# Queries gated ahead of the group sums, weight halves behind the exponentials, and banks of its own for the last key's root

## The chip, the cores and the metric

The kernel runs on the 8 cores of one Trainium2 chip. No core talks to another. Each computes 128 of the 1024 output rows and recomputes for itself what it needs of the earlier rows. The time is that of the slowest core, in microseconds (us) of the device. A core has a matrix engine (TensorE), a vector engine (VectorE), a scalar engine (ScalarE), a general engine (GpSimd) and a queue engine (SyncE). Each takes its own instructions strictly in the order in which the program lists them, and waits where an instruction asks for the count of a semaphore.

## The reference

Two layers over x (1024 x 1024, f32). Cut to what matters here:

```python
# layer 0: convolution module, output projection, residual, gated embedding -> h
k, v = split(rmsnorm(h, kv_norm_g) @ w_kv)           # shared keys and values
k = rope_partial(rmsnorm(k per head, k_norm_g))      # 16 heads of 64
# layer 1
proj = rmsnorm(h) @ w_in_b                           # queries of 3 groups, and a gate
for g, (window, dil) in enumerate(((128, 1), (512, 4), (2048, 16))):
    q = rope_partial(rmsnorm(proj[group g] per head, q_norm_g[g]))
    o[g], lse[g] = dilated_attention(q, k, v, window // dil, dil)
o = sum over g of softmax(lse over g)[g] * o[g]
h = h + (o * silu(gate)) @ w_out_b                   # then the gated embedding, output
```

Merging the groups by their softmax denominators is the same as one softmax over the scores of all three groups, and so the kernel does it: one exponential over 1280 scores per query and head, after which the parts of the row that belong to the same keys are added up.

## The kernel before, in words

All matrix products of the first layer and the projections run in three passes (high x high, low x high, high x low) over operands split into a high and a low half. The weights come as 512 KB blocks of 128 x 1024. A raw block lands in one of three buffers (`W_raw`), ScalarE copies it to the high half (`W_hi`, line 951, four buffers), GpSimd subtracts the two for the low half (`W_lo`, line 481), and only then may the matmuls of the block start. A raw buffer is free again when the low half of its block is made, so block n is fetched when the low half of block n-3 is done; a buffer of halves is free when the matmuls of block n-4 are done.

The last stage but one makes the shared keys, eight pairs of heads (`PAIRS`), one gemm each, and with them the first query projections. For key m ScalarE copies the accumulator with the gain (line 1310) and squares it (line 1313), VectorE adds eps (`key_eps`, line 1612), TensorE sums over the head (`key_stat`, line 622), ScalarE takes the logarithm from the banks `STAT` and the exponential into `r_k` (lines 1328, 1333), and VectorE turns the key in five steps (`rotate`, lines 1717 to 1729). Step 0 multiplies by the root, 1 and 3 by cosine and sine, 2 is a shuffle, 4 an add.

The attention follows, in 16 slots s, one per head; a pair of heads has an even and an odd slot. In slot s

- TensorE makes the scores of head s in three matmuls (line 831); in an odd slot it then turns the queries of the next pair (`turn_queries`, line 820) and weighs the values of the pair before (line 853); it transposes the probabilities of head s-1 (`turn_probs`, line 843), in an even slot the gates too (line 862), and projects half of the queries two pairs on (`project`, line 794, two weight blocks).
- VectorE takes the masked maxima of the three groups (line 1662, three instructions, each with a read of its accumulator), then adds up the groups (`add_groups`, lines 1671, 1674, 1676), scales the gates and gates the output in odd slots (lines 1686, 1695), and in even slots does the next pair's queries (`query`, lines 1629 to 1648: root sums, rotation, and the gate `sg` last). `KEY_STEPS` says in which slot a step of the last two keys is done.
- ScalarE prepares the next pair's query in even slots (lines 1247 to 1258), copies the turned queries in odd ones (line 1281), does the exponentials (line 1290) and copies the transposed probabilities (line 1297) and gates (line 1303). Ahead of the exponentials it makes the high halves of two weight blocks (`query_weights_hi`), which the projection of the next slot uses.

The engines' order is that of the written program; nothing plans it. In slots 12 to 15 the first parts of the output projection follow (line 871), then the embedding gate and the output.

## Time and profile before

| | us |
|---|---|
| median of the 3 runs shown (1040.36 to 1102.63) | 1046.82 |
| the profiled execution, its time | 1040.4 |
| its span on the slowest core, core 3 | 1038.6 |
| spans of the 8 cores | 1033.0 to 1038.6 |

| engine, core 3 | busy, share of the span |
|---|---|
| TensorE | 997.4 us, 96% |
| VectorE | 734.3 us, 71% |
| GpSimd | 617.0 us, 59% |
| ScalarE | 469.1 us, 45% |

The shares are means over stages that have different limits, and a matmul is counted busy while it stands in the pipeline. The stage that the change touches runs from about 866 us to 978.6 us of the span; there TensorE is busy 89% of the time and its granted clock is 0.94 of full speed on the mean. After it come 60.0 us with a granted clock of 1.00. The line numbers are those of the kernel before.

### The profile page before, as it was taken

To read this page: it belongs to the slowest core of one execution; us is meant where nothing else is said; L and a number is where in the kernel's file an instruction comes from. 1 tells how busy PE (TensorE), PEld (TensorE's weight loads), DVE (VectorE), ACT (ScalarE), POOL (GpSimd) and SP (SyncE) were. 2 spreads that over 40 slices of the span, in tenths; PEclk is the share of its full clock that TensorE was granted. 3 is DMA by queue.
4 is the path that set the end of the run, shared out by engine and by line. 5 is a ranking of instruction groups with operands and counts; after the bars stand their busy time and mean duration, and the time that the engine had idled before them with its cause. 6 is when DMAs were issued, how large, how long until landed. Compare 5 with 4: busy or idle time off the path is not lost.

```text
span 1038.6 us, 12772 instructions; the slowest of 8 cores (1033.0 to 1038.6 us)
## 1 busy us (share of the span) xinstructions
PE 997.4 (96%) x4918; PEld 848.0 (82%) x4918; DVE 734.3 (71%) x881; ACT 469.1 (45%) x622; POOL 617.0 (59%) x345
## 2 busy tenths in 40 slices
PE   7999999999999999899999999899999998898998
PEld 6787888788788888899889999899779996666553
DVE  5986999999999999996893113777110787777631
ACT  7466555456555464526540003333213446565532
POOL 1058889888889889867685455455443357555100
PEclk9999999999999999999999999999999999899999
DMA  8312111111121121266672222212211143434360
GB/s 250 111 41 76 55 54 68 41 57 59 42 75 41 41 75 41 89 184 183 198 206 74 82 61 61 61 62 72 68 65 44 58 115 110 142 114 129 129 219 38
DMA packets 29004, 95.90 MB, mean 92 GB/s; under 512 B 3472, under 2 KB 3984, under 8 KB 28944
## 3 DMA queue, kind: packets, MB, share of 16 engines
q1 hardware_dynamic: 22752, 79.43, 24.3%
q10 hardware_dynamic: 6192, 15.67, 5.0%
q8 instruction: 39, 0.64, 0.2%
q14 instruction: 21, 0.17, 0.1%
HBM read 88.79 MB, written 6.29 MB: 92 GB/s over the span
## 4 chain that ended last, share of the span: by engine, by line
PE 38%; DVE 35%; POOL 11%; issue 8%; ACT 4%; DMA 3%; DVEq 0%; SPq 0%; POOLq 0%; ACTq 0%
PE psum L601 21%; DVE psum L1505 21%; POOL part L514 7%; PE psum L758 6%; POOL W_lo L481 3%; PE psum L871 3%; PE psum L853 2%; PE psum L794 2%; DMA sin<-z_dram 2%; DVE prob L1671 1%; PE psum L831 1%; DVE prob L1662 1%; PE psum L622 1%; DVE Y L1509 1%; DMA W_raw<-in_w 1%
## 5 line engine op out<-in xcount | busy, mean ns | idle before, releaser
L481 POOL TENSOR_TENSOR W_lo<-W_raw,W_hi 128x1024 fp32r<-128x1024 f32 x117 | 300.1, 2571 | 166.9 <-ACT W_hi L951 164.4
L601 PE MATMUL psum<-U,W_hi 128*128 128x512 f32 (+1 forms) x1536 | 380.6, 370 | 12.9 <-DVE W_lo L1432 3.7
L1505 DVE SCALAR_TENSOR_TENSOR psum<-glu,vecs,psum 128x720 f32<-128x720 f32 x351 | 341.4, 973 | 19.9 <-issue 7.8
L601 PEld LDWEIGHTS psum<-U,W_hi 128*128 128x128 f32 x1536 | 278.4, 189 | 58.1 <-issue 5.6
L514 POOL TENSOR_TENSOR part<-part,prod 128x720 f32<-128x720 f32 x112 | 195.6, 1746 | 58.1 <-ACT prod L1041 47.2
L601 PE MATMUL psum<-U,W_lo 128*128 128x512 f32 (+1 forms) x768 | 220.0, 368 | 0.0
L601 PEld LDWEIGHTS psum<-U,W_lo 128*128 128x128 f32 x768 | 141.5, 189 | 20.3
L601 PE MATMUL psum<-UK,W_hi 128*128 128x352 f32 x512 | 117.0, 330 | 8.9 <-DVE UK L1401 3.1
L1041 ACT ACTIVATE prod<-glu,vecs 128x720 f32<-128x720 f32 x112 | 97.4, 891 | 46.6 <-POOL part L514 46.6
L601 PEld LDWEIGHTS psum<-UK,W_hi 128*128 128x128 f32 x512 | 88.8, 192 | 12.4 <-DVE YR L1542 4.2
L601 PE MATMUL psum<-UK,W_lo 128*128 128x352 f32 x384 | 95.0, 329 | 0.0
L951 ACT ACTIVATE W_hi<-W_raw 128x1024 fp32r<-128x1024 f32 x91 | 93.7, 1048 | 2.8 <-DMA W_raw<-in_w 2.8
L490 POOL TENSOR_TENSOR zero<-zero 128x1 f32<-128x1 f32 x31 | 7.8, 251 | 119.9 <-PE psum L601 86.7
L601 PEld LDWEIGHTS psum<-UK,W_lo 128*128 128x128 f32 x384 | 68.6, 193 | 0.0
L1049 ACT ACTIVATE psum<-part 128x720 f32<-128x720 f32 x15 | 11.6, 776 | 124.9 <-DVE Y L1509 88.9
L601 PE MATMUL psum<-YR,W_hi 128*128 128x352 f32 x256 | 63.3, 329 | 0.0
L1571 DVE TENSOR_TENSOR H<-H,psum 128x704 f32<-128x704 f32 x8 | 7.0, 887 | 74.7 <-PE psum L601 74.6
L1612 DVE TENSOR_TENSOR k_square<-k_square,SIG 128x704 f32<-128x704 f32 x8 | 9.0, 1126 | 54.9 <-ACT k_square L1313 54.9
L601 PEld LDWEIGHTS psum<-YR,W_hi 128*128 128x128 f32 x256 | 45.7, 193 | 0.0
L1671 DVE TENSOR_TENSOR prob<-prob 128x384 f32<-128x384 f32 x16 | 22.8, 1426 | 25.6 <-ACT prob L1290 25.6
L831 PE MATMUL psum<-keys,qT 64*128 64x384 f32 (+1 forms) x96 | 38.6, 535 | 1.0 <-ACT r_k L1328 1.0
L758 PE MATMUL psum<-W_hi,V_hi 128*128 128x512 f32 (+1 forms) x96 | 37.8, 394 | 0.0
(193 smaller groups left out, 1421.7 us busy)
## 6 DMA issues: line engine op xcount, KB each, us to landing
W_raw<-in_w SPq DMA_DIRECT2D x122, 512.0 KB, 4.0
W<-in_w SPq DMA_DIRECT2D x18, 512.0 KB, 4.8
z_dram<-TMP ACTq DMA_DIRECT2D x16, 352.0 KB, 3.9
XF<-in_xT SPq DMA_DIRECT2D x7, 512.0 KB, 12.2
H<-in_xkT ACTq DMA_DIRECT2D x8, 352.0 KB, 5.8
cos<-z_dram ACTq DMA_DIRECT2D x6, 352.0 KB, 4.8
sin<-z_dram ACTq DMA_DIRECT2D x6, 352.0 KB, 5.4
H<-z_dram ACTq DMA_DIRECT2D x4, 352.0 KB, 9.4
```

Source lines behind the costliest of these rows:

```text
L481: pool.tensor_tensor(W_lo[:, n % PARTS, :], W_raw[:, n % RAWS, :], W_hi[:, n % PARTS, :].bitcast(F32), ALU.subtract).then_inc(w_split, 1)
L514: pool.tensor_tensor(part[:, c % 2, :], part[:, c % 2, :], prod[:, g % 2, :], ALU.add).then_inc(part_add, 1)
L601: last = pe.matmul(acc[:, to:to + n_cols], w[:, n % PARTS, cols], xs, start=start and j == 0, stop=stop and j == 2)
L758: last = pe.matmul(bank(V_BANKS[t])[0:tn, :], x[:, k, t0:t0 + tn], w[:, n % PARTS, cols], start=k == 0 and j == 0, stop=k == KT - 1 and j ...
L794: last = pe.matmul(QP[pair % 2], x[:, k, :], w[:, n % PARTS, cols], start=k == 0 and i == 0, stop=k == KT - 1 and i == 2)
L831: pe.matmul(SC[g], qT[rows, pair % 2, g, :], ks, start=True, stop=True, skip_group_check=True).then_inc(sc_ready, 1)
L853: last = pe.matmul(PVO, v_tile(t)[0:tn, pair * P:(pair + 1) * P], probT[0:tn, :, t * P:(t + 1) * P], start=t == 0, stop=t == TILES - 1, sk ...
L871: last = pe.matmul(accs[h], x, W1[:, n % SLOTS1, h * BANK:(h + 1) * BANK], start=start, stop=stop, skip_group_check=True)
L951: act.activation(W_hi[:, n % PARTS, :], W_raw[:, n % RAWS, :], ACT.Copy).then_inc(w_hi_act, 1)
L1041: act.activation(prod[:, g % 2, :], tap(c % 2, k), ACT.Copy, scale=vec(V_CW + c * TAPS + k)).then_inc(prod_ready, 1)
L1505: dve.scalar_tensor_tensor(out=CONV, in0=src, scalar=vec(V_CW + c * TAPS + j), in1=CONV, op0=ALU.mult, op1=ALU.add).then_inc(conv_step, 1)
L1671: dve.tensor_tensor(pr[:, MID:G2W], pr[:, MID:G2W], pr[:, G2W + NEAR:MASKS], ALU.add).then_inc(p_step, 1)
```

## The change

It moves work in the order of four engines and gives one value another place. No instruction is added or taken away; the number of them is the same on each engine.

- ScalarE: `query_weights_hi(s + 1)` stands behind `exps(s)`, and so ahead of the copies of the turned probabilities, where it stood ahead of `exps(s)`.
- VectorE: in even slots `query` stands between `maxima` and `add_groups`. Step 0 of the last key but one moves from ahead of slot 0 into slot 0, its other steps to slots 1 to 4.
- The last key's statistic goes to banks 4 and 5 (`LAST_STAT`) and its root to the buffer `k_square` (`LAST_ROOT`), so ScalarE's logarithm no longer waits for the key step that reads `r_k`. Its sum with eps stands ahead of the first `query`.
- TensorE: the last key's statistic comes before the first `turn_queries`; the eight transposes of H come behind the scores of slot 0, and ScalarE's copy of them behind the exponentials of slot 0. The scores of slot 0 wait for seven logarithms, not eight.

```diff
-KEY_STEPS = {0: (PAIRS - 2, 1), 1: (PAIRS - 2, 2), 2: (PAIRS - 2, 3), 3: (PAIRS - 2, 4),
-             5: (PAIRS - 1, 0), 6: (PAIRS - 1, 1), 7: (PAIRS - 1, 2), 8: (PAIRS - 1, 3), 9: (PAIRS - 1, 4)}
+KEY_STEPS = {s: (PAIRS - 2 + s // 5, (s % 5,)) for s in range(10)}
...
+        LAST_STAT = two(K_ACC[PAIRS - 1])
+        LAST_ROOT = k_square
...
-                add_stat(blk[:, :], halves(k_square[:, :]), STAT, True, True, k_stat)
+                add_stat(blk[:, :], halves(k_square[:, :]), LAST_STAT if m == PAIRS - 1 else STAT, True, True, k_stat)
...
+            key_stat(PAIRS - 1)
             turn_queries(0)
-
-            pe.wait_ge(k_sq, PAIRS)
-            for k in range(KT):
-                last = pe.transpose(bank(4, 2)[:, k * P:(k + 1) * P], queries(H[:, k, :]), ident[:, :])
-            last.then_inc(hq_turned, 1)
-            key_stat(PAIRS - 1)
             project(1, 3, 4)
 
-            pe.wait_ge(k_log, PAIRS)
+            pe.wait_ge(k_log, PAIRS - 1)
...
                 scores(s)
+                if s == 0:
+                    pe.wait_ge(k_log, PAIRS)
+                    for k in range(KT):
+                        last = pe.transpose(bank(4, 2)[:, k * P:(k + 1) * P], queries(H[:, k, :]), ident[:, :])
+                    last.then_inc(hq_turned, 1)
...
                 if m == PAIRS - 1:
-                    query_copy(0)
                     query_weights_hi(0)
 
-                    query_log(0)
+                root = LAST_ROOT if m == PAIRS - 1 else r_k
                 act.wait_ge(k_stat, m + 1)
-                if m:
+                if 0 < m < PAIRS - 1:
                     act.wait_ge(k_step, 4 * (m - 1) + 1)
                 tables(LOG_EXP)
-                act.activation(halves(r_k[:, :]), STAT, ACT.Ln).then_inc(k_log, 1)
+                act.activation(halves(root[:, :]), LAST_STAT if m == PAIRS - 1 else STAT, ACT.Ln).then_inc(k_log, 1)
                 if m == PAIRS - 1:
+                    query_copy(0)
+                    query_log(0)
                     query_exp(0)
...
-            act.wait_ge(hq_turned, 1)
-            act.activation(hq[:, :], bank(4, 2), ACT.Copy).then_inc(hq_ready, 1)
             for s in range(HEADS):
                 pair, hh = s // 2, s % 2
                 if hh == 0:
                     if pair + 1 < PAIRS:
                         query(pair + 1)
-                    query_weights_hi(s + 1)
-                else:
-                    query_weights_hi(s + 1)
-                    if pair + 1 < PAIRS:
-                        query_copy(pair + 1)
+                elif pair + 1 < PAIRS:
+                    query_copy(pair + 1)
                 exps(s)
+                if s == 0:
+                    act.wait_ge(hq_turned, 1)
+                    act.activation(hq[:, :], bank(4, 2), ACT.Copy).then_inc(hq_ready, 1)
+                query_weights_hi(s + 1)
                 if s:
                     copy_turned(s - 1)
...
-                        if m + 1 < PAIRS:
+                        if m + 1 < PAIRS - 1:
                             key_eps(m + 1)
-                        dve.tensor_tensor(turned_k[:, :], gained[m % 2][:, :], r_k[:, :], ALU.mult).then_inc(k_step, 1)
+                        root = LAST_ROOT if m == PAIRS - 1 else r_k
+                        dve.tensor_tensor(turned_k[:, :], gained[m % 2][:, :], root[:, :], ALU.mult).then_inc(k_step, 1)
...
             for m in range(PAIRS - 2):
                 rotate(m)
+            key_eps(PAIRS - 1)
             query(0)
-            rotate(PAIRS - 2, [0])
 
             for s in range(HEADS):
                 maxima(s)
+                if s % 2 == 0 and s // 2 + 1 < PAIRS:
+                    query(s // 2 + 1)
                 add_groups(s)
                 if s % 2:
                     gate_scale(s // 2)
                     if s >= 3:
                         output(s // 2 - 1)
-                if s % 2 == 0 and s // 2 + 1 < PAIRS:
-                    query(s // 2 + 1)
                 if s in KEY_STEPS:
-                    rotate(KEY_STEPS[s][0], [KEY_STEPS[s][1]])
+                    rotate(*KEY_STEPS[s])
```

VectorE in slot 2, before, from the last maximum on (`prob` holds a head's probabilities, `r` the query's root sums, `sg` its gate):

```order
L1662 ISA prob,small<-psum,masks,small,r_77 128x512
L1671 TENSOR_TENSOR prob<-prob 128x384
L1674 RECIPROCAL linv<-small 128x1
L1676 TENSOR_TENSOR prob<-prob 128x192
L1629 TENSOR_REDUCE r_77<-qsq 128x6
L1635 TENSOR_TENSOR rope_b<-psum,gsin 128x96
L1637 TENSOR_TENSOR qtok<-psum,qgain 128x6x48
L1640 TENSOR_TENSOR psum<-psum,gcos 128x6x16
L1643 TENSOR_TENSOR qtok<-psum,rope_b 128x6x16
L1648 TENSOR_TENSOR sg<-psum,gsig 128x128
L1726 TENSOR_TENSOR shuf<-shuf,sin 128x704
```

And in the changed kernel:

```order
L1663 ISA prob,small<-psum,masks,small,r_77 128x512
L1630 TENSOR_REDUCE r_77<-qsq 128x6
L1636 TENSOR_TENSOR rope_b<-psum,gsin 128x96
L1638 TENSOR_TENSOR qtok<-psum,qgain 128x6x48
L1641 TENSOR_TENSOR psum<-psum,gcos 128x6x16
L1644 TENSOR_TENSOR qtok<-psum,rope_b 128x6x16
L1649 TENSOR_TENSOR sg<-psum,gsig 128x128
L1672 TENSOR_TENSOR prob<-prob 128x384
L1675 RECIPROCAL linv<-small 128x1
L1677 TENSOR_TENSOR prob<-prob 128x192
L1725 STREAM_SHUFFLE shuf<-turned_k 128x704
```

The six instructions of the query went ahead of the three of the group sums; the key step behind them is an earlier one than before, the shuffle.

ScalarE in slot 2, before: the query's preparation, then what stands around the exponentials (`prob`):

```order
L1247 ACTIVATE qsq<-psum 128x384
L1252 ACTIVATE gsig<-psum 128x128
L1255 ACTIVATE gsig<-gsig,eps_d 128x128
L1258 ACTIVATE gsig<-gsig 128x128
L951 ACTIVATE W_hi<-W_raw 128x1024 x2
L1290 ACTIVATE prob,small<-prob,small 128x1280
L1297 ACTIVATE probT<-psum 128x768
```

In the changed kernel:

```order
L1248 ACTIVATE qsq<-psum 128x384
L1253 ACTIVATE gsig<-psum 128x128
L1256 ACTIVATE gsig<-gsig,eps_d 128x128
L1259 ACTIVATE gsig<-gsig 128x128
L1291 ACTIVATE prob,small<-prob,small 128x1280
L952 ACTIVATE W_hi<-W_raw 128x1024 x2
L1298 ACTIVATE probT<-psum 128x768
```

The two high halves went behind the exponentials, and with that ahead of the copy to `probT`.

TensorE at the start of the attention, before (the last projection block of pair 1 is shown by its first matmul):

```order
L820 MATMUL psum<-ident,qtok 128x128 x3
L885 MATMUL psum<-ident,H 128x128 x8
L622 MATMUL psum<-k_square,blk 128x352 x2
L794 MATMUL psum<-W_hi,u_hi 128x512
L831 MATMUL psum<-keys,qT 128x384 x2
L831 MATMUL psum<-keys,qT 128x512
```

In the changed kernel:

```order
L623 MATMUL psum<-k_square,blk 128x352 x2
L821 MATMUL psum<-ident,qtok 128x128 x3
L795 MATMUL psum<-W_hi,u_hi 128x512
L832 MATMUL psum<-keys,qT 128x384 x2
L832 MATMUL psum<-keys,qT 128x512
L896 MATMUL psum<-ident,H 128x128 x8
```

The statistic (`k_square,blk`) went ahead of the turned queries, the transposes of H behind the first scores.

## Rows read from the trace of the kernel before

**Rows 1.** The chain of waits, slot 4: start, length, what.
```profile
915.54 2.68 DVE prob L1671
```

**Rows 2.** Waits of TensorE, 867 us to the end: total, times, longest.
```profile
PE psum L820 <- DVE sg L1648: 10.3, 7, 3.2
```

**Rows 3.** TensorE in order of time, slots 5 and 6: start, length.
```profile
916.56 2.41 PE L831 MATMUL psum<-keys,qT 64*128 64x384 f32 x6
920.32 0.55 PE L820 MATMUL psum<-ident,qtok 128*128 128x128 f32 x3 [1.35 <-DVE sg L1648]
920.71 2.32 PE L853 MATMUL psum<-probT,v_many 128*128 128x256 f32 x10
...
923.59 0.87 PE L843 MATMUL psum<-ident,prob 128*128 128x128 f32 x6
...
927.18 2.41 PE L831 MATMUL psum<-keys,qT 64*128 64x384 f32 x6
...
933.24 2.41 PE L831 MATMUL psum<-keys,qT 64*128 64x384 f32 x6
...
978.56 2.41 PE L831 MATMUL psum<-keys,qT 64*128 64x384 f32 x6
```

**Rows 4.** VectorE in order of time, slots 4 and 12.
```profile
915.54 2.68 DVE L1671 TENSOR_TENSOR prob<-prob 128x384 f32<-128x384 f32 x1 [1.52 <-ACT prob L1290]
...
918.53 0.55 DVE L1629 TENSOR_REDUCE r<-qsq 128x6 f32<-128x384 f32 x1
...
920.19 0.61 DVE L1662 CUSTOM_DVE_ANT_0 prob<-psum,masks,r 128x384 f32<-128x384 f32 x1
...
983.59 0.56 DVE L1671 TENSOR_TENSOR prob<-prob 128x384 f32<-128x384 f32 x1 [1.52 <-ACT prob L1290]
...
984.45 0.55 DVE L1629 TENSOR_REDUCE r<-qsq 128x6 f32<-128x384 f32 x1
```

**Rows 5.** ScalarE in order of time, slot 4.
```profile
911.96 1.99 ACT L951 ACTIVATE W_hi<-W_raw 128x1024 fp32r<-128x1024 f32 x2
914.05 1.37 ACT L1290 ACTIVATE prob<-prob,small 128x1280 f32<-128x1280 f32 x1
```

**Rows 6.** GpSimd in order of time, slot 4.
```profile
913.07 4.73 POOL L481 TENSOR_TENSOR W_lo<-W_raw,W_hi 128x1024 fp32r<-128x1024 f32 x2 [5.66 <-ACT W_hi L951]
```

**Rows 7.** Line L1720, a key step, 850 to 960 us: ns min/median/max.
```profile
L1720 DVE TENSOR_TENSOR keys<-turned_k,cos x4: 882/1927/2973, 849.3 to 936.9; 128x704 f32<-128x704 f32 x4
```

**Rows 8.** Raw weight blocks from 870 to 960 us.
```profile
DMA to landing us min/median/max: 3.4/3.6/4.4
```

**Rows 9.** TensorE at the start of the attention stage.
```profile
868.57 1.04 PE L885 MATMUL psum<-ident,H 128*128 128x128 f32 x8
870.86 1.45 PE L622 MATMUL psum<-k_square,blk 128*128 128x352 f32 x4 [1.25 <-DVE k_square L1612]
...
874.68 2.41 PE L831 MATMUL psum<-keys,qT 64*128 64x384 f32 x6 [0.99 <-ACT r_k L1328]
...
880.02 2.41 PE L831 MATMUL psum<-keys,qT 64*128 64x384 f32 x6
885.66 0.90 PE L820 MATMUL psum<-ident,qtok 128*128 128x128 f32 x3 [3.23 <-DVE sg L1648]
```

**Rows 10.** VectorE there.
```profile
868.05 2.76 DVE L1612 TENSOR_TENSOR k_square<-k_square,SIG 128x704 f32<-128x704 f32 x1
```

**Rows 11.** GpSimd there.
```profile
867.69 2.37 POOL L481 TENSOR_TENSOR W_lo<-W_raw,W_hi 128x1024 fp32r<-128x1024 f32 x1 [2.89 <-ACT W_hi L951]
870.28 5.71 POOL L481 TENSOR_TENSOR W_lo<-W_raw,W_hi 128x1024 fp32r<-128x1024 f32 x2 [0.22 <-ACT W_hi L951]
```

**Rows 12.** Window of slots 1 and 2: length, busy PE to POOL, granted clock, DMA.
```profile
885.70:902.10 16.40, 15.12 (x52) 10.30 (x52) 12.28 (x30) 10.43 (x19) 9.68 (x4) 0.81 0.46 140
```

**Rows 13.** Cores.
```profile
core 1: 1036.4 us, clock 0.990
```

**Rows 14.** Line L1676, the second add: ns min/median/max.
```profile
L1676 DVE TENSOR_TENSOR prob<-prob x16: 357/359/2383, 881.6 to 1003.1; 128x192 f32<-128x192 f32 x16
```

More of the change, by code:

```diff
@@ L1332, in _ @@
                 tables(LOG_EXP)
-                act.activation(halves(r_k[:, :]), halves(r_k[:, :]), ACT.Exp, scale=-0.5).then_inc(k_root, 1)
-            act.wait_ge(hq_turned, 1)
-            act.activation(hq[:, :], bank(4, 2), ACT.Copy).then_inc(hq_ready, 1)
+                act.activation(halves(root[:, :]), halves(root[:, :]), ACT.Exp, scale=-0.5).then_inc(k_root, 1)
             for s in range(HEADS):
```

## The prediction

> **What bounds the kernel now.** I read the cores first, then the chain of waits, then TensorE's waits in the attention stage, and last each engine's order of time there. The stage begins when the last root of the keys is made (about 868 us) and runs to the first matmul of slot 12 (slot s is head s) at 978.56 [rows 3]. What follows is 60.0 us to the span's end of 1038.6, and there TensorE hardly waits. The change touches nothing before 866 us.
>
> In the stage, TensorE waits for VectorE before it turns the queries, 10.3 us in 7 waits [rows 2]. One odd slot shows it: scores at 916.56, done 2.35 us later, then 1.35 us idle until the turn at 920.32 [rows 3]. The chain goes back from that turn over the query work (from 918.53) to the first sum of groups, L1671, which takes 2.68 us at 915.54 [rows 1, 4]. At 983.59 the same instruction takes 0.56 us [rows 4]. The difference lies at GpSimd: two low halves of weights run from 913.07 for 4.73 us [rows 6], because ScalarE made the high halves at 911.96, ahead of the exponentials at 914.05 [rows 5]. The second low half starts at 915.43, the sum arrives at 915.54 and stands until it ends at 917.8. So two things are late in each pair: the sum waits for GpSimd, and the query is queued behind the sum.
>
> **The steady pair.** Both parts of the change hit this. On VectorE the query now stands between the maxima and the sums, where VectorE idles for the exponentials anyway (the maxima end as the exponentials start at 914.05, the sum started at 915.54 [rows 4, 5]). A query takes 918.53 to 920.19, 1.66 us [rows 4], so the gate is ready at 915.7, and TensorE wants it at 918.91: the wait of 1.35 us is gone, with 3 us to spare. On ScalarE the high halves now start 1.36 us after the exponentials do, and the low halves 1.11 us behind those (911.96 to 913.07 [rows 5, 6]), so 2.47 us after the exponentials start. In an odd slot the sums begin 1.49 us after that start and have issued their last add 0.6 us later; in an even slot they begin at 1.66 and issue the last at 2.25. Both are ahead of GpSimd, the even one by 0.2 us only. The three sum instructions then take 0.86 us (983.59 to 984.45 [rows 4]) instead of 3.0.
>
> TensorE's own work for a pair is 916.56 to 933.24 less the wait, 16.68 - 1.35 = 15.33 us [rows 3]. The five pairs from scores(2) to scores(12) then take 76.7 us.
>
> Can the others keep 15.33? VectorE: from even exponentials at E the sums end at E+2.5, and the key step behind them (two inputs in the state buffer; 2.97 us where a low half was in its way, 0.88 without [rows 7]) meets the first low half and waits for its end at E+4.85, ends at E+5.65; maxima 2.45 us; the odd slot is the same: one loop is 16.2 us, and 14.6 or less where the step is the shuffle, which I take as free of the wait. VectorE so falls behind by up to 1 us, and TensorE needs it 3.7 us later (the sums of an odd slot end at t+14.0, t being the even scores; their transposes are at t+17.7). GpSimd: the odd slot's second low half ends at about t+19.7 and is used at t+19.9. That is the closest meeting. ScalarE: the copies of turned probabilities and gates now stand behind two high halves (2.0 us) and end at t+8.0, or 9.0 when VectorE is 1 us late; TensorE wants them at t+8.8. I allow 0.8 us in all for these.
>
> I cost the moved high halves at nothing else: the raw block arrives 3.4 to 4.4 us after its issue [rows 8], and it is issued when the low half three blocks before it is done, 7 us or more before its use; only in slot 1 does it come 0.7 us late, ahead of nothing urgent.
>
> **The start.** Now the query of pair 0 stands before the last key's sum with eps, which takes 2.76 us at 868.05 under a low half [rows 10, 11]; TensorE gets its statistic at 870.86 after 1.25 us idle, then waits 0.99 us for the root before scores(0) at 874.68 [rows 9]. After: that sum starts at 866.8, 0.9 us ahead of the low half (867.69); the statistic runs at 867.8; the query follows, turned at 869.4; the low half that the last projection block needs ends at 870.1 [rows 11]; the block takes 1.65 us. The logarithm waits for no key step, having its own banks and buffer, and scores(0) no longer waits for it. Scores(0) starts at 871.85, 2.8 us earlier. Bounds: 0, if the sum lands behind the low half after all, and 3.8, where no wait is left.
>
> Slot 0 then takes 5.34 us on TensorE (874.68 to 880.02) plus 1.03 for the eight transposes of H moved into it (868.57 [rows 9]); slot 1 is an odd slot without weighing of values: 10.62 - 1.35 - 2.88 = 6.4 (916.56 to 927.18; weighing 920.71 to 923.59 [rows 3]), plus 0.6 for the second low half of slot 0, made only after the exponentials. In the profile before, slot 1 has an idle time of 3.23 us [rows 9] and then a granted clock of 0.81 in its window [rows 12]: about 2 us lost to 1.2 GHz stretches behind idle times, and these I take as gone.
>
> **The sum.** Scores(0) to scores(12): 5.34 + 1.03 + 6.4 + 0.6 + 76.7 + 0.8 = 90.9 against 874.68 to 978.56 = 103.9, so 13.0 us. With the 2.8 of the start 15.8 us. Core 1 enters the stage 0.7 us later than core 3 and has lost less in it (span 1036.4 [rows 13]); it is the slowest afterwards. That leaves 15.1: the profiled execution's 1040.4 us becomes 1025.3; I say 1025. The median of the runs shown, 1046.8, lies 0.6% above that execution.
>
> Two rules of the Trainium skill bear on this. "SBUF — State Buffer", section "Who interferes with whom", says that issue order decides who holds the shared pair, for the whole instruction: by it the sums have 0.2 us of safety and no more, which is the first rival. "TensorE: Matmul & The Clock Gate", section "A second HAM failure mode: psum-queue depth-cycling", says that small idle times between groups of matmuls let the clock swing; by it the lost clock would stay, which is rival F.
>
> **Rivals.**
> A: GpSimd gets in ahead of the even slot's last add. For: 0.2 us of margin, and that add has taken 2.38 us once, where 0.36 is its median [rows 14]. Against: the distances repeat to 0.02 us from pair to pair. It adds 2.7 us to VectorE's loop in the pairs of slots 4, 6 and 8 (16.2 + 2.7 = 18.9 against 15.33): 10.7 less 3 of slack, so 1033.
> B: the low halves come late to the projections. The margin is 0.2 us; a pair of them with a VectorE instruction between took 5.71 us instead of 4.73 (870.28 [rows 11]). With 1.3 us in each of five pairs: 1032.
> C, slower: ScalarE stands behind a raw block that has not landed, and with it the copies that the weighing waits for. The block has about 1.5 us of slack beyond its 3.6 us; from a landing time of some 8 us on, five pairs lose 3.1 us each and the gain is gone; at 12 us it is 1025 + 5 x 7 = 1060. The rows show 4.4 at most.
> D: the change frees nothing, since TensorE waits for the sums instead. By the distances above, the transposes come 5 us behind the even slot's sums; only with A would it be so.
> E: more than counted. All idle and slow stretches of the stage give 18.9 on core 3, 18.2 on core 1: 1022.
>
> F: the clock still falls. Idle times of 0.4 to 0.6 us stay before the turn of pair 0, before the last projection block and in slot 1; if behind them a stretch at 1.2 GHz costs the 2 us that it cost in slots 1 and 2 [rows 12], it is 1027. For: the level fell there after idle time. Against: it followed 3.23 us of it, and after 1.35 us at 920.32 the weighing ran at full pace [rows 3].
>
> **Chances.** Forecast (1023 to 1027) 0.57; A 0.10; B 0.10; C 0.03; D 0.02; E 0.08; F 0.10. The range is 1020 to 1036: E less the spread of executions, up to A plus some. 2% of this kernel is 20.9 us, about what a measurement can tell from no change. The forecast is 1.5% under the profiled execution, but 2.1% under the median shown, so if the runs before lie at the higher of the two levels it counts as faster by over 2%: 0.22. Within 2%: 0.75. Slower by over 2%: 0.03.
>
> **What would show it.** Right: no wait of TensorE for the gate (L821 now), L1672 at 0.56 us in every slot, scores(even) to scores(even) at 15.3, scores(12) near 963, granted clock near 1 throughout the stage. Start wrong: a 2.8 us sum with eps, or scores(0) later than 873. A: L1677 at about 2.4 us in even slots. B: projections with a pause between their two blocks. C: idle time of ScalarE before high halves. The prediction fails as a whole if VectorE's loop, not TensorE's, sets the pair: then pairs are 16.2 or more and the key steps with 2.97 us are on the chain.

## The result, and the profile after

| | before | after |
|---|---|---|
| median of 20 runs each, us | 1041.11 (1040.12 to 1149.34) | 1034.71 (1032.52 to 1146.31) |
| the profiled execution, us | 1040.4 | 1032.52 |
| its span on the slowest core, us | 1038.6 (core 3) | 1030.7 (core 0) |

The ratio is 0.9937, 95% interval 0.991 to 0.9964. In some executions, of before and after alike, some cores ran at a lower granted clock and the time is longer (the highest times in the brackets); the ratio compares like executions with each other, and where it and a median differ, the ratio counts. The forecast was 1025 with a range of 1020 to 1036: the time lies in the range, but the gain is 6.4 us against some 15 forecast.

The start of the stage on core 0, in order of time (start, length, engine, line, operation, what ended the idle time before it): first VectorE's sum with eps, then TensorE. It answers to [rows 9] and [rows 10]. Line numbers of after are one higher than before in most places.

```profile
867.07 0.89 DVE L1613 TENSOR_TENSOR k_square<-k_square,SIG 128x704 f32<-128x704 f32 x1 [0.22 <-ACT k_square L1314]
868.04 1.42 PE L623 MATMUL psum<-k_square,blk 128*128 128x352 f32 x4
869.67 0.55 PE L821 MATMUL psum<-ident,qtok 128*128 128x128 f32 x3 [0.21 <-DVE sg L1649]
872.07 2.41 PE L832 MATMUL psum<-keys,qT 64*128 64x384 f32 x6
...
878.24 2.41 PE L832 MATMUL psum<-keys,qT 64*128 64x384 f32 x6
...
885.35 2.41 PE L832 MATMUL psum<-keys,qT 64*128 64x384 f32 x6
```

The statistic runs with no wait in front of it, the idle times of 1.25, 0.99 and 3.23 us are gone, and the scores of slot 0 come at 872.07 instead of 874.68. These are two cores that enter the stage at different times: the last matmul of the projection ahead of it starts at 867.44 on core 3 before and at 867.81 on core 0 after. From the end of the last key's gemm to the scores of slot 0 it is 12.2 us before and 9.2 us after, on each of the eight cores. So the new start brings 3.0 us, of which 0.4 are lost again to the later entry. Slots 0 and 1 take 13.28 us (872.07 to 885.35) where they took 17.66 before (the scores of slot 2 stood at 892.34).

The same view in slots 7 to 10 answers to [rows 3]:

```profile
925.34 2.41 PE L832 MATMUL psum<-keys,qT 64*128 64x384 f32 x6
927.69 0.55 PE L821 MATMUL psum<-ident,qtok 128*128 128x128 f32 x3
929.85 2.40 PE L854 MATMUL psum<-probT,v_many 128*128 128x256 f32 x10 [1.62 <-ACT probT L1298]
...
936.41 2.41 PE L832 MATMUL psum<-keys,qT 64*128 64x384 f32 x6
...
947.03 2.40 PE L854 MATMUL psum<-probT,v_many 128*128 128x256 f32 x10 [1.68 <-ACT probT L1298]
...
953.59 2.41 PE L832 MATMUL psum<-keys,qT 64*128 64x384 f32 x6
```

The turn of the queries follows the scores at once: the wait of 1.35 us before it is gone. But behind it a new one of 1.62 us stands, before the weighing, for ScalarE's copy of the turned probabilities. The waits of TensorE from slot 2 to slot 12 (total, times, longest) say the same, and answer to [rows 2]:

```profile
PE psum L854 <- ACT probT L1298: 5.5, 4, 1.7
PE psum L854 <- ACT glT L1304: 1.5, 1, 1.5
PE psum L863 <- DVE gl L1687: 0.6, 1, 0.6
```

The scores of the even slots 2 to 12 start at 885.35, 903.18, 919.29, 936.41, 953.59 and 970.70: pairs of 17.83, 16.11, 17.12, 17.18 and 17.11 us, 85.35 in all, where before it was 86.22. So the profiled execution's 7.9 us are 2.6 at the start, 4.4 in slots 0 and 1, and 0.9 in five pairs that should have brought 9.5. Even the 0.9 is within the differences between cores: over all eight the five pairs take 84.8 to 87.6 us before and 85.2 to 87.1 after. From the scores of slot 12 to the end it is 60.0 us, as before. The window of the stage (length, busy time of TensorE, its weight loads, VectorE, ScalarE and GpSimd, granted clock, DMA share, GB/s), for which [rows 12] had a clock of 0.81 in one part:

```profile
866.90:963.00 96.10, 88.54 (x362) 56.82 (x360) 80.39 (x174) 62.09 (x106) 57.16 (x24) 1.00 0.40 126
```

That is core 0. Cores 2 and 4 show 1.00 too, but the other five show 0.95 to 0.98 in the same window: on each of them one or two weighings behind a wait of 1.5 to 1.7 us take 3.8 to 4.6 us instead of 2.4. Core 3 in slot 7, where the granted clock is 0.72 from 919 to 937:

```profile
925.96 4.60 PE L854 MATMUL psum<-probT,v_many 128*128 128x256 f32 x10 [1.62 <-ACT probT L1298]
```

**Where the pair is lost.** VectorE on core 0 in order of time, from the masked maxima of slot 6 to those of slot 8; this answers to [rows 4]:

```profile
923.09 0.62 DVE L1663 CUSTOM_DVE_ANT_0 prob<-psum,masks,r 128x384 f32<-128x384 f32 x1
...
926.89 0.28 DVE L1649 TENSOR_TENSOR sg<-psum,gsig 128x128 f32<-128x128 f32 x1
927.09 0.55 DVE L1672 TENSOR_TENSOR prob<-prob 128x384 f32<-128x384 f32 x1
...
927.67 0.36 DVE L1677 TENSOR_TENSOR prob<-prob 128x192 f32<-128x192 f32 x1
927.94 0.89 DVE L1722 TENSOR_TENSOR keys<-turned_k,cos 128x704 f32<-128x704 f32 x1
928.74 0.61 DVE L1663 CUSTOM_DVE_ANT_0 prob<-psum,masks,r 128x384 f32<-128x384 f32 x1
...
932.68 1.09 DVE L1672 TENSOR_TENSOR prob<-prob 128x384 f32<-128x384 f32 x1 [1.53 <-ACT prob L1291]
...
933.81 2.49 DVE L1677 TENSOR_TENSOR prob<-prob 128x192 f32<-128x192 f32 x1
936.23 2.51 DVE L1687 TENSOR_SCALAR gl<-sg,linv 128x64 f32<-128x64 f32 x2
938.65 0.60 DVE L1696 TENSOR_TENSOR oT<-psum,glT 64x128 f32<-64x128 f32 x2
...
940.27 0.62 DVE L1663 CUSTOM_DVE_ANT_0 prob<-psum,masks,r 128x384 f32<-128x384 f32 x1
```

GpSimd at the same time, answering to [rows 6], and the scaling of the gates over the whole run (ns min/median/max):

```profile
928.03 5.33 POOL L482 TENSOR_TENSOR W_lo<-W_raw,W_hi 128x1024 fp32r<-128x1024 f32 x2 [6.63 <-ACT W_hi L952]
933.68 4.84 POOL L482 TENSOR_TENSOR W_lo<-W_raw,W_hi 128x1024 fp32r<-128x1024 f32 x2 [0.32 <-ACT W_hi L952]
...
L1687 DVE TENSOR_SCALAR gl<-sg,linv x16: 242/249/2420, 884.4 to 995.7; 128x64 f32<-128x64 f32 x16
```

In the even slot the query and the sums are as forecast: the query is through at 927.1, and the two adds take 0.55 and 0.36 us. The key step takes 0.89 us, less than forecast, since it is issued 0.1 us ahead of the low half (927.94 against 928.03). In the odd slot the first low half starts at 933.68, the second add is issued 0.13 us later and stands until 936.3, when that low half ends. The second low half begins, and the first of the two gate scalings stands until 938.5. The add and the two scalings, 0.36 and 0.41 us of work, hold VectorE from 933.81 to 938.65. The maxima of slot 8 then start at 940.27, 3.86 us after the scores (936.41), and everything behind them is late. Before the change all 16 gate scalings of core 3 took 0.247 to 0.249 us:

```profile
L1686 DVE TENSOR_SCALAR gl<-sg,linv x16: 247/248/249, 891.7 to 1003.6; 128x64 f32<-128x64 f32 x16
```

"SBUF — State Buffer" of the Trainium skill, section "Who interferes with whom", counts the scaling (`tensor_scalar`) among the operations that can take the port pair shared with GpSimd, in a mode that uses two ports, and says that whoever is first holds it for the whole instruction. The rows agree: 0.25 us alone, 2.42 behind a low half of 2.4.

ScalarE there, answering to [rows 5]:

```profile
925.55 1.36 ACT L1291 ACTIVATE prob<-prob,small 128x1280 f32<-128x1280 f32 x1 [4.71 <-DVE small L1663]
...
926.91 1.99 ACT L952 ACTIVATE W_hi<-W_raw 128x1024 fp32r<-128x1024 f32 x2
928.80 0.79 ACT L1298 ACTIVATE probT<-psum 128x768 f32<-128x768 f32 x1
...
931.20 1.36 ACT L1291 ACTIVATE prob<-prob,small 128x1280 f32<-128x1280 f32 x1 [0.64 <-DVE small L1663]
...
932.56 1.04 ACT L952 ACTIVATE W_hi<-W_raw 128x1024 fp32r<-128x1024 f32 x1
934.87 1.06 ACT L952 ACTIVATE W_hi<-W_raw 128x1024 fp32r<-128x1024 f32 x1 [1.27 <-DMA W_raw<-in_w]
```

ScalarE stands 4.7 us for VectorE's maxima before the even slot's exponentials. Its copy for the weighing comes at 928.80, and TensorE takes it at 929.85. The row names ScalarE as the one that TensorE waits for, which allows two readings. **Theory 1:** VectorE sets the pair, through the low halves that the second add and the gate scaling of the odd slot now meet. **Theory 2:** ScalarE's new order sets it, since the copy now stands behind two high halves (1.9 us). The loop of VectorE adds up without a gap for the first reading: masked maxima to masked maxima is 923.09 to 940.27 = 17.18 us, with 1.5 us idle in it, for exponentials that themselves follow the maxima. The other cores bear this out: on six of them that distance is 17.2 us as well, also on cores where slow stretches make TensorE's own pairs uneven (15.3 to 19.5 us). Only on core 3 did the maxima of slot 8 wait for TensorE (18.9 us), behind the slow weighing shown above.

### The profile page after: what moved, and what is told of

Same layout as the page of the kernel before. It is cut to its first block, busy times and chain, and to the rows that moved or that the text cites. A ratio compares the mean times of both kernels' runs of the same rounds, so it can differ in the third digit from the quotient of the medians.

```text
span 1030.7 us, 12770 instructions; the slowest of 8 cores (1027.8 to 1030.7 us)
## 1 busy us (share of the span) xinstructions
PE 992.6 (96%) x4918; PEld 843.4 (82%) x4918; DVE 735.9 (71%) x881; ACT 468.2 (45%) x622; POOL 616.9 (60%) x345
## 4 chain that ended last, share of the span: by engine, by line
PE 41%; DVE 33%; POOL 11%; issue 8%; ACT 4%; DMA 2%; ACTq 0%; DVEq 0%; POOLq 0%
PE psum L602 23%; DVE psum L1506 21%; POOL part L515 7%; PE psum L759 6%; POOL W_lo L482 3%; PE psum L872 3%; PE psum L795 2%; PE psum L832 2%; PE psum L854 2%; ACT W_hi L952 1%; PE psum L623 1%; DVE Y L1539 1%; DVE Y L1510 1%; DMA cos<-z_dram 1%; DVE prob L1663 1%
## 5 line engine op out<-in xcount | busy, mean ns | idle before, releaser
L1291 ACT ACTIVATE prob<-prob,small 128x1280 f32<-128x1280 f32 x16 | 21.8, 1364 | 35.9 <-DVE small L1663 35.6
```

The costliest lines, as they stand in the source:

```text
L1291: act.activation(prob[:, s % 2, :], prob[:, s % 2, :], ACT.Exp, bias=low, scale=-1.0, accum_out=small[:, 8 + s % 2:9 + s % 2]).then_inc(p_ ...
```

## The experiments

The ratios are to the kernel before, run beside each on the same chip. In the table, "five pairs" is the time from the scores of slot 2 to those of slot 12 on core 0 (core 2 for the gates on ScalarE), "gate scaling" the two instructions in the steady odd slots.

| run | median, us | ratio [95%] | five pairs, us | gate scaling, us |
|---|---|---|---|---|
| before (core 3) | 1041.11 | 1 | 86.22 | 0.41 |
| after | 1034.71 | 0.9937 [0.991, 0.9964] | 85.35 | 2.5 |
| only_halves | 1041.03 | 1.0031 [0.9991, 1.0071] | 89.56 | 2.5 |
| only_query | 1030.15 | 0.9899 [0.9881, 0.9916] | 79.07 | 0.41 |
| only_start | 1043.11 | 0.9976 [0.9933, 1.002] | 86.19 | 0.41 |
| no_start | 1037.32 | 0.9967 [0.9919, 1.0015] | 85.53 | 2.5 |
| query_start | 1041.98 | 0.9854 [0.982, 0.9889] | 77.17 | 0.41 |
| tiny_low | 1024.53 | 0.9843 [0.9826, 0.9861] | 76.26 | 0.41 |
| tiny_low_before | 1035.94 | 0.9864 [0.9843, 0.9884] | 77.17 | 0.41 |
| gates_scalar | 1024.91 | 0.9855 [0.9774, 0.9936] | 76.42 | 0.58 (ScalarE) |
| odd_late | 1025.02 | 0.983 [0.9764, 0.9895] | 76.69 | 0.41 |
| odd_late_gates | 1025.21 | 0.9858 [0.9779, 0.9937] | 77.04 | (ScalarE) |

For query_start and tiny_low_before the kernel before had a median of 1062.46 beside them; their ratios, on 1041.1, give 1026 and 1027. The interval of gates_scalar touches that of the change, and the traces decide there: its five pairs take 76.4 us on every core, those of the change 85.2 or more.

### The parts alone

**only_halves**: the kernel before, with the high halves behind the exponentials.

```diff
-                    query_weights_hi(s + 1)
-                else:
-                    query_weights_hi(s + 1)
-                    if pair + 1 < PAIRS:
-                        query_copy(pair + 1)
+                elif pair + 1 < PAIRS:
+                    query_copy(pair + 1)
                 exps(s)
+                query_weights_hi(s + 1)
```

> The kernel before, with one part of the change: the two high halves behind the exponentials in every slot; the query stays behind the group sums, the start stays. Theory 1 (the port): in odd slots the low halves now start 2.5 us after the exponentials do and meet the gate scaling, two instructions of 0.25 us that each wait out a low half (2.5 us more each); in even slots the sums are free. The pair is then near 17 us like before, so about 1037 to 1042, with gate scaling at 2.4 us and more in the trace. Theory 2 (ScalarE's order: the copies of turned probabilities behind two high halves are what TensorE waits for, the gates do no harm): the pair is 15.5 to 16.5 us and the time near 1034, and gate scaling at 2.4 us is on nobody's path.

VectorE in slot 5 of it:

```profile
919.21 0.56 DVE L1669 TENSOR_TENSOR prob<-prob 128x384 f32<-128x384 f32 x1 [1.52 <-ACT prob L1290]
...
919.80 0.36 DVE L1674 TENSOR_TENSOR prob<-prob 128x192 f32<-128x192 f32 x1
920.08 2.56 DVE L1684 TENSOR_SCALAR gl<-sg,linv 128x64 f32<-128x64 f32 x2
```

The sums are free in every slot (0.56 us where [rows 1] had 2.68), and the gate scaling pays for it. The run is no faster than before, where Theory 2 had 1034, and TensorE still waits for the gate, in 5 waits of 7.3 us in all. The pairs are longer than the 17 us expected (89.56 / 5 = 17.9), and the time stays the same because slots 0 and 1 take 13.2 us instead of 17.66. The move alone only shifts the meeting from one VectorE instruction to another.

**only_query**: the kernel before, with `query` between `maxima` and `add_groups`.

```diff
                 maxima(s)
+                if s % 2 == 0 and s // 2 + 1 < PAIRS:
+                    query(s // 2 + 1)
                 add_groups(s)
                 if s % 2:
                     gate_scale(s // 2)
                     if s >= 3:
                         output(s // 2 - 1)
-                if s % 2 == 0 and s // 2 + 1 < PAIRS:
-                    query(s // 2 + 1)
```

> The kernel before, with one other part alone: the query of the next pair ahead of the group sums. Theory 1: TensorE no longer waits for the gate (1.35 us per pair gone), the sums still wait for low halves but nobody waits for them, and the gate scaling stays free because the odd slot's low halves start ahead of its exponentials; pair 15.3 to 16 us, 1030 to 1035, which is as good as the whole change or better. Theory 2: the copies are not behind the high halves here either, so the same 1030 to 1035. If it comes out at 1038 or more, the collision of the sums matters after all and both are short of something.

It is 4.6 us faster than the whole change. The first sum still waits for a low half (up to 2.64 us), but the gate no longer stands behind it. TensorE waits for the sums only three times, 2.8 us in all, 1.35 of them in slot 2. Two of the five pairs take 15.25 us, and the longest, 17.09, is the one with that wait.

**only_start**: the change with the high halves and the query in their old places.

> The changed kernel with high halves and query back in their old places, so only the start is changed: the last key's root in banks and a buffer of its own, its sum with eps ahead of the first query, the transposes of H in slot 0. Both theories: scores(0) 2.6 to 2.8 us earlier than before (872 instead of 874.7), the steady pair as before (16.7 to 18.0 us), about 1037 to 1039.

The start comes: the scores of slot 0 follow the last key's gemm after 9.2 us on every core, as in the change. The five pairs stay as before (86.19 us on core 0, 84.8 to 87.5 over the cores). The median, 1043.1, misses the 1037 to 1039 expected; the profiled execution took 1038.0. With an interval of 4.5 us to each side the ratio can't show a gain of 3 us, so it is the traces that show it.

**no_start**: the two order changes without the new start.

> The kernel before with both the high halves behind the exponentials and the query ahead of the sums, but the old start. Theory 1: pair 17.1 us as in the changed kernel, start 3 us later: about 1037 to 1039, that is, the two parts together win nothing over the query alone. Theory 2: the same time, so this run only sizes what the start brings.

Five pairs of 85.53 us, as in the change. So the start has no part in the long pair. Against only_query it shows what the moved halves cost behind the moved query: 7.2 us.

**query_start**: the change with its high halves ahead of the exponentials again.

> The change with its third part taken back: queries ahead of the sums and the new start stay, the high halves of the query weights stand ahead of the exponentials again. Theory 1 (the halves moved behind the exponentials put GpSimd's low halves onto the gate scaling and the second add of the odd slots): those two are free again (0.25 and 0.4 us), the first sum of groups waits 2.7 us again but nobody waits for it, so the pair is that of the run with the query move alone (1030.2) and the start takes its 2.7 us off: 1026 to 1029, with pairs near 16.2. Theory 2 (the gains of the parts do not add, since an earlier start shifts the low halves against VectorE's order): 1030 or more, with the start earlier and pairs of 16.7 or more.

Theory 1 had 1026 to 1029, and the ratio gives 1026; the pairs are 15.25 to 15.9 us, shorter than the 16.2 it had. Cores 0 to 5, at granted clocks of 0.993 or more, have spans of 1018.0 to 1022.0 us, where the cores of the change have 1027.8 to 1030.7. VectorE and GpSimd in slot 9 to 10:

```profile
945.57 0.41 DVE L1689 TENSOR_SCALAR gl<-sg,linv 128x64 f32<-128x64 f32 x2
...
951.45 1.41 DVE L1674 TENSOR_TENSOR prob<-prob 128x384 f32<-128x384 f32 x1
...
947.71 4.73 POOL L482 TENSOR_TENSOR W_lo<-W_raw,W_hi 128x1024 fp32r<-128x1024 f32 x2 [7.61 <-ACT W_hi L952]
```

The sum that stands behind a low half is at a place with slack: TensorE waits for the sums 0.5 us in all. All that the change gains, and 8.7 us more, comes without the part that moves the halves.

### Taking away the suspected cost

**tiny_low**: the change, in which GpSimd computes 8 of 1024 columns of each low half from the third query weights on.

```diff
             def low_part(n):
+                if n >= AT_KQ["q", 2, 0]:
+                    pool.tensor_tensor(W_lo[:, n % PARTS, 0:8], W_raw[:, n % RAWS, 0:8],
+                                       W_hi[:, n % PARTS, 0:8].bitcast(F32), ALU.subtract).then_inc(w_split, 1)
+                    return
```

> The changed kernel, but from the query blocks of pair 2 on GpSimd makes only the first 8 columns of a low half, so the low pass of these projections is not the reference's. Nothing of GpSimd stands in VectorE's way from slot 0 on, and raw buffers come free earlier. Theory 1: all VectorE instructions at their short lengths, pair 15.3 us, about 1024 to 1026. Theory 2: the two high halves still stand ahead of the copies, so TensorE still waits 1.6 us per pair for them, apart from the 1.2 us of raw block waits: pair 16.2 us or more and about 1029 to 1031.

TensorE, slots 8 to 12 of it:

```profile
926.47 2.41 PE L836 MATMUL psum<-keys,qT 64*128 64x384 f32 x6
...
941.72 2.41 PE L836 MATMUL psum<-keys,qT 64*128 64x384 f32 x6
...
956.97 2.41 PE L836 MATMUL psum<-keys,qT 64*128 64x384 f32 x6
```

Pairs of 15.25 us, with no wait of TensorE between the scores of slot 2 and those of slot 12: near the forecast's 15.33, and its time of 1025. ScalarE's order was that of the change, so Theory 2 can't hold as the whole cause. This run also frees the raw buffers earlier; gates_scalar below does not.

**tiny_low_before**: the same in the kernel before.

> The kernel before, in which GpSimd computes only 8 of 1024 columns of each low half from the third query weights on (part of the computation is left out). It prices what VectorE's waiting for GpSimd costs the kernel before, in its own order. Theory 1 (only the meeting of low halves with short VectorE instructions makes the pair long, in both orders): the first sum takes 0.56 us in place of 2.68, the query is ready 2.1 us earlier, TensorE's wait of 1.35 us per pair goes, and the time is that of the changed kernel without low halves plus the start it lacks: 1024.5 + 2.7 = 1027, range 1025 to 1030. Theory 2 (the order before costs the gate wait by itself, with or without low halves): 1034 or more, with the wait before the turn still over 1 us.

1027 by its ratio, 15.25 us per pair from slot 4 on, and 1.9 us of waiting for the gate left. The order before loses next to nothing by itself: without the low halves it is within 3 us of the changed one, and the five pairs differ by 0.9 us (77.17 against 76.26); the rest is put down to the start.

**gates_scalar**: the change with the gate scaling on ScalarE, behind its copy of the turned probabilities; the order of the high halves is untouched.

```diff
...
+                for hh in range(2):
+                    cols = slice(hh * HEAD, (hh + 1) * HEAD)
+                    act.activation(gl[:, pair % 2, cols], sg[:, pair % 3, cols], ACT.Copy,
+                                   scale=linv[:, hh:hh + 1]).then_inc(gl_ready, 1)
...
                 if s:
                     copy_turned(s - 1)
+                if hh:
+                    gate_scale(pair)
...
                 if s % 2:
-                    gate_scale(s // 2)
```

> The changed kernel with the gate scaling of odd slots on ScalarE (two activations behind the copy of the turned probabilities) instead of VectorE. ScalarE's order is otherwise the changed one, high halves ahead of the copies. Theory 1: VectorE loses two waits for low halves of up to 2.5 us per pair, keeps that of the second add and the key steps; pair 15.4 to 16 us, 1025 to 1029. Theory 2: nothing of the order ahead of the copies changed, so TensorE waits as now: pair 17.1 us, 1034 to 1036.

Slots 7 and 8 on core 2, first VectorE, then TensorE, then ScalarE:

```profile
927.34 0.68 DVE L1685 TENSOR_TENSOR prob<-prob 128x384 f32<-128x384 f32 x1 [1.52 <-ACT prob L1291]
928.05 0.36 DVE L1690 TENSOR_TENSOR prob<-prob 128x192 f32<-128x192 f32 x1
932.59 0.62 DVE L1676 CUSTOM_DVE_ANT_0 prob<-psum,masks,r 128x384 f32<-128x384 f32 x1 [2.62 <-PE psum L832]
...
922.30 2.41 PE L832 MATMUL psum<-keys,qT 64*128 64x384 f32 x6
925.03 2.32 PE L854 MATMUL psum<-probT,v_many 128*128 128x256 f32 x10
...
921.15 1.99 ACT L952 ACTIVATE W_hi<-W_raw 128x1024 fp32r<-128x1024 f32 x2
923.05 0.79 ACT L1298 ACTIVATE probT<-psum 128x768 f32<-128x768 f32 x1
```

The time is 1024.9, where Theory 2 had 1034 to 1036. The copy still stands behind two high halves, and the weighing follows without a wait. VectorE is now idle 2.62 us before the maxima, so TensorE sets the pair. With the gate scaling gone from VectorE, the second add of the odd slot is free too (0.36 us): with VectorE on time, it is issued ahead of the low half instead of 0.13 us behind it. So in the change the add is caught only because VectorE is late already. It is no second cost, though. In slot 5 on core 1 of the change the add was issued ahead of the low half, and the gate scaling alone paid for both:

```profile
913.78 4.77 DVE L1687 TENSOR_SCALAR gl<-sg,linv 128x64 f32<-128x64 f32 x2
```

That is 4.4 us over its 0.41, where the caught add and the gate scaling of core 0 are 4.2 us over theirs, and the maxima of slots 4 and 6 lie 17.2 us apart as elsewhere. VectorE pays once for each of the two low halves in an odd slot, whichever instruction stands there.

### A remedy in the order

**odd_late**: the change, in whose odd slots the high halves come behind the copy of the turned probabilities.

```diff
-                query_weights_hi(s + 1)
+                if not hh:
+                    query_weights_hi(s + 1)
                 if s:
                     copy_turned(s - 1)
+                if hh:
+                    query_weights_hi(s + 1)
```

> The changed kernel, but in odd slots the order on ScalarE is exponentials, copy of the turned probabilities, then the two high halves; even slots as changed. Theory 1: the odd slot's low halves start 2 us later, behind the second add and the gate scaling, which run at 0.36 and 0.25 us; VectorE's loop drops below 15.3 us and TensorE sets the pair: 15.3 to 15.6 us, 1024 to 1027. Theory 2: the copy that TensorE waits for is that of the odd slot before it, made in an even slot, where the order is unchanged; so the wait of 1.6 us stays, 1033 to 1035. Against both: the low halves come late to the projection of the even slot (margin under 1 us), then a pause between its two blocks and about 1028.

VectorE and GpSimd in its slot 7:

```profile
924.90 0.69 DVE L1675 TENSOR_TENSOR prob<-prob 128x384 f32<-128x384 f32 x1 [1.52 <-ACT prob L1291]
...
925.63 0.36 DVE L1680 TENSOR_TENSOR prob<-prob 128x192 f32<-128x192 f32 x1
925.91 0.41 DVE L1690 TENSOR_SCALAR gl<-sg,linv 128x64 f32<-128x64 f32 x2
...
928.23 2.37 POOL L482 TENSOR_TENSOR W_lo<-W_raw,W_hi 128x1024 fp32r<-128x1024 f32 x1 [3.05 <-ACT W_hi L952]
```

The low halves start 2 us behind the gate scaling. Pairs are 15.25 us but for the first (15.68), and the time is 1025.0: 9.7 us under the change and 16 under before, the same as gates_scalar (1024.9) within the noise. In its even slots the copy stands behind the high halves as in the change (a copy at 920.62, behind high halves from 918.73), and TensorE waits for it nowhere.

**odd_late_gates**: both remedies.

> Both edits: in odd slots copy, gate scaling on ScalarE, then the high halves. Theory 1: at most 0.5 us better than the late halves alone, since the gates are free there already; ScalarE's halves start 0.5 us later, so the projections may wait: 1024 to 1028. Theory 2: as the late halves alone.

1025.2: they don't add, since each alone brings the pair to TensorE's 15.25. Theory 1 stands, Theory 2 falls.

## Why the prediction was wrong, step by step

- **The start.** Right: the sum with eps at 867.07 (866.8 forecast) for 0.89 us, scores of slot 0 at 872.07 (871.85). The new order brings 3.0 us for 2.8; 0.4 of it don't show, since core 0 after enters the stage that much later than core 3 before.
- **Slots 0 and 1.** Right: 13.28 us against 5.34 + 1.03 + 6.4 + 0.6 = 13.4, with the granted clock at 1.00.
- **Rival F**, the falling clock, did happen in the pairs that follow, though not on core 0, by which the time is counted: five of the eight cores have a granted clock of 0.95 to 0.98 in the stage, with slow weighings behind waits of 1.5 to 1.7 us. The forecast's argument against it, that the weighing ran at full pace after 1.35 us of idle time, holds for that place only. On three of the five it cost nothing that the five pairs show (85.2 to 85.6 us, as on core 0), since VectorE set the pace; on cores 3 and 6 it cost 1.4 to 1.8 us. The rule of the Trainium skill that stood behind it ("TensorE: Matmul & The Clock Gate", section "A second HAM failure mode: psum-queue depth-cycling": small idle times between groups of matmuls let the clock swing) agrees with these five cores; cores 0, 2 and 4, with the same waits, stayed at 1.00. In tiny_low and odd_late, where those waits are gone, all eight cores show 1.00 in the stage.
- **The wait for the gate** is gone, and the sums of the even slots are free, with the 0.2 us of safety holding: rival A did not happen where it was placed.
- **TensorE's own pair.** Right in size: 15.33 forecast, 15.25 where nothing holds it (tiny_low, odd_late, gates_scalar).
- **"Can the others keep 15.33?" is the step that failed.** VectorE's loop was put at 16.2 us or 14.6, with two key steps behind low halves and all else free. It measures 17.1 to 17.2 us. The key steps of the even slots were cheaper than forecast (0.89 instead of 2.97). But the odd slot was called "the same" as the even one, and there the gate scaling stands between the sums and the key step. The text has no term for it: in the trace of before it takes 0.41 us, in slots in which no low half runs beside it, and so it was left at nothing, though the moved halves start just there. It measured 2.5 us. The gating of the output behind it (0.60 us) has no term either. The second add took another 2.49: its lead over GpSimd was forecast at 0.4 us (2.1 against 2.47 behind the start of the exponentials), but with VectorE late the odd exponentials follow the even ones by only 5.65 us, the first sum stands 0.5 us behind the even slot's second low half, and the lead is gone (2.61 against 2.48). So VectorE meets both low halves of the odd slot, where the forecast had it meet one. Together 2.13 + 2.10 + 0.53 = 4.8 us per pair are on the loop; by this estimate it would be 17.2 - 4.8 = 12.4 us without them, well under TensorE's 15.25.
- The text did name the sign of this failure, pairs of 16.2 or more with VectorE's loop as the bound, but gave it no chance of its own among the rivals, and expected key steps of 2.97 us on it, not the gate scaling.
- **ScalarE's allowance of 0.8 us** was for the copies behind the high halves. The rows of after show 1.6 us of TensorE's waiting in a pair, at just that place; the experiments show it to be VectorE's lateness passed on, and the allowance itself not used (gates_scalar has no wait there).
- Rival C: the second raw block of an odd slot did make ScalarE wait, up to 1.27 us, too short to matter; the raw buffers come free later, as the low halves do.
- **The sum.** 7.7 us lie between the scores of slots 0 and 12 (98.63 us against 90.9), 0.2 at the start (2.6 for 2.8): 1040.4 - 15.8 + 7.9 = 1032.5, the profiled execution. The 0.7 us allowed for a slowest core that enters the stage later were 0.4, and they are in the 2.6 already. The median of 20 runs lies 2.2 us above that execution. So 7.9 - 0.7 + 2.2 and 0.3 of rounding make the 9.7 us between 1034.7 and 1025. That the time lies in the stated range is no merit of the mechanism: it is near the upper end of 1036, which was set for a rival that did not happen.

## What to carry to other kernels

When a block of GpSimd work is moved, list every VectorE instruction that will then run beside it, with the small ones, and price each at the length of the GpSimd instruction, not at the time that it took where nothing ran beside it. The damage is not in proportion to the work: two places with 0.8 us of work together cost 4.2 us more. And look at the leads: an instruction whose lead over the GpSimd start is shorter than the delay of the one before it will be caught in its place, as the second add was here; what VectorE pays in all is set by how many of the GpSimd instructions it meets. Moving the producer of the GpSimd work behind the last such instruction (here two lines in ScalarE's order) brought 9.7 us, where making the sums free brought none.

## What the runs showed of the hardware

- A `tensor_scalar` of 128x64, f32, from the state buffer to the state buffer, 0.25 us alone, takes 2.3 us or more when it is issued just behind the start of a low half (128x1024, 2.4 us on GpSimd). In slot 1 of the run after the two of a pair took 4.69 us beside two low halves that started at 884.25 and took 4.83; so VectorE gets in between two GpSimd instructions, with one instruction, and then waits again:

```profile
884.44 4.69 DVE L1687 TENSOR_SCALAR gl<-sg,linv 128x64 f32<-128x64 f32 x2
```

- The other order was seen too: a low half issued 0.1 us behind a key step of 0.89 us on VectorE pays for it. The pair of low halves at 928.03 takes 5.33 us, where 4.7 is the rule.
- A wait is put down to the engine that came last: here the rows name ScalarE for TensorE's new waits, and three runs that leave ScalarE's even slots as they are (tiny_low, gates_scalar, odd_late) have none of them.
- The granted clock can differ between cores that run the same program with the same waits: after waits of 1.62 us the weighing took 2.40 us on core 0 and 4.60 us on core 3 of one execution.
